# The layer norm ahead of the MLP folded into the MLP's first product, in a hybrid decoder step on eight cores

## The diff under test

The weight is applied before the product and everything else of the norm after it. With w and b the norm's weight and bias, norm(r) W = rstd * ((r*w) W) - mean * rstd * (w W) + b W. So `act_s` takes r*w for the 36 tokens, made slab by slab as the `wo` slabs are turned, and its columns 36 and 37 (the place of the convolution's two tokens, no longer used) take b and w. The product of an `up` slab then has the rows (r*w) W, b W and w W, and the turning product, with `fold1` in the place of `fold`, multiplies by rstd on the diagonal, by -mean*rstd for the row of w and by 1 for that of b. Mean and rstd are made beside the first `up` slabs. The plan:

```diff
@@ plan @@
         waiting.append([1, ("evac", kind, j)])
-        waiting.append([2, ("turn", kind, j)])
+        waiting.append([FIRST_TURN if (kind, j) == ("up", 0) else 2, ("turn", kind, j)])
+        if kind in ("wo", "down"):
+            waiting.append([3, ("gather", kind, j)])
+        waiting.sort(key=lambda entry: entry[0])
...
     for j in range(NJ):
         slab("wo", j)
-    flush()
-    step(("norm", 1, 0))
-    for j in range(FT // ST):
+    slab("up", 0, between={3: over("stat", 0)})
+    slab("up", 1, between={0: over("stat", 1), 1: over("stat", 2), 2: over("stat", 3)})
+    slab("up", 2)
+    slab("up", 3, between={0: over("apply", 0), 2: over("apply", 1)})
+    slab("up", 4, between={0: over("apply", 2), 2: over("apply", 3)})
+    for j in range(5, FT // ST):
         slab("up", j)
```

`FIRST_TURN` is 5: `up` 0 is turned after the first unit of `up` 2. The gather of the mean is an entry of its own, one unit behind the turn. The rest, engine by engine:

```diff
@@ native, by_pool: POOL splits nothing any more @@
-    return (kind, j) != ("up", 0) and i % SU in NATIVE.get((kind, j), NATIVE_LATER.get(kind, ()))
+    return i % SU in NATIVE.get((kind, j), NATIVE_LATER.get(kind, ()))
@@ TensorE @@
                         if j == 0:
                             pe.wait_ge(x1_ready, i + 1)
+                            pe.wait_ge(cols_ready, 1)
...
+                    if (of, j) == ("up", 0):
+                        pe.wait_ge(scale_ready, 1)
+                    to_tokens = fold1 if of == "up" else fold
...
+                elif kind == "stat" and j == 1:
+                    pe.wait_ge(red_ready, 3)
+                    nc.tensor.matmul(take(1)[:, 0:TOK], mean_of[:, :], red[:, 0:TOK], start=True, stop=True).then_inc(var_full, 1)
@@ ScalarE @@
-                elif kind == "norm":
-                    rows = r if j == 1 else on
+                elif kind == "norm" or kind == "stat" and j == 0:
+                    rows, at = (r, 2) if kind == "stat" else (on, 4)
...
+                elif kind == "stat" and j == 2:
+                    act.wait_ge(v_ready, 1)
                     nc.scalar.activation(red_root[:, 0:TOK], var_own[:, :], ACT.Sqrt).then_inc(rstd_ready, 1)
-                    if j == 1:
-                        for n in range(NJ):
-                            kts = slice(ST * n, ST * (n + 1))
-                            act.wait_ge(row_ready, n + 1)
-                            nc.scalar.activation(act_s[:, kts, 0:TOK], r[:, kts, :], ACT.Copy).then_inc(xhi1_ready, 1)
@@ VectorE, at the turn of a wo slab, after r @@
+                        if of == "wo":
+
+                            dve.wait_ge(r_ready, j + 1)
+                            w_col = par[:, P_L1W + ST * j:P_L1W + ST * (j + 1)].unsqueeze(2)
+                            tt(rw[:, kts, :], r[:, kts, :], w_col.to_broadcast([P, ST, TOK]), ALU.mult).then_inc(rw_ready, 1)
+                            dve.wait_ge(rw_ready, j + 1)
+                            nc.vector.tensor_copy(act_s[:, kts, 0:TOK], rw[:, kts, :]).then_inc(x1_hi, 1)
+                            dve.wait_ge(x1_hi, j + 1)
+                            tt(act_s[:, kts, LOW:LOW + TOK], rw[:, kts, :], act_s[:, kts, 0:TOK].bitcast(F32), ALU.subtract)\
+                                .then_inc(x1_ready, 1)
@@ VectorE: stat 0 (mean, deviations), stat 1 (sum of squares), stat 2 (variance) are the norm's operations; stat 3 @@
+                    step(ts(rstd[:, :], twice[:, 0:TOK], 0.5, None, ALU.mult))
+                    step(tt(shift[:, :], mean[:, :], rstd[:, :], ALU.mult))
+                    tt(fold1[:, :], fold[:, 0:TOK], rstd[0:rows, :], ALU.mult)
+                    step(tt(fold1_t[:, :], fold[:, CONV:CONV + TOK], shift[0:rows, :], ALU.mult))
+                    step(tt(fold1[:, :], fold1[:, :], fold1_t[:, :], ALU.add))
+                    tt(fold1[:, :], fold1[:, :], fold[:, CONV + TOK:CONV + 2 * TOK], ALU.add).then_inc(scale_ready, 1)
+                elif kind == "apply":
+                    kts, shape = slice(ST * j, ST * (j + 1)), [P, ST, TOK]
+                    w_col, b_col = (par[:, at + ST * j:at + ST * (j + 1)].unsqueeze(2) for at in (P_L1W, P_L1B))
+                    step(tt(r[:, kts, :], r[:, kts, :], w_col.to_broadcast(shape), ALU.mult))
+                    step(tt(r[:, kts, :], r[:, kts, :], rstd[:, None, :].to_broadcast(shape), ALU.mult))
+                    step(tt(r[:, kts, :], r[:, kts, :], b_col.to_broadcast(shape), ALU.add))
@@ POOL, after the last gb unit @@
+                    pool.wait_ge(half_done, 2 * UNIT_OF["gb", NJ - 1, SU - 1] + 2)
+                    for at, col in ((TOK, P_L1B), (TOK + 1, P_L1W)):
+                        nc.gpsimd.tensor_copy(act_s[:, :, at:at + 1], par[:, col:col + KT].unsqueeze(2)).then_inc(cols_hi, 1)
+                    pool.wait_ge(cols_hi, 2)
+                    for at, col in ((TOK, P_L1B), (TOK + 1, P_L1W)):
+                        ins = nc.gpsimd.tensor_tensor(act_s[:, :, LOW + at:LOW + at + 1], par[:, col:col + KT].unsqueeze(2),
+                                                      act_s[:, :, at:at + 1].bitcast(F32), ALU.subtract)
+                    ins.then_inc(cols_ready, 1)
```

More of the change, by code:

```diff
@@ L506, in load_half @@
                     if last in SPLIT_OF:
[L507 removed]
+                        sp.wait_ge(lo_ready, SPLIT_OF[last] + 1)
                     else:
@@ L1046, in split_low, with deviations @@
                         .then_inc(lo_ready, 1)
+            def deviations(rows):
+                for half in range(2):
+                    kts = slice(KT // 2 * half, KT // 2 * (half + 1))
+                    tt(rows[:, kts, :], rows[:, kts, :], mean[:, None, :].to_broadcast([P, KT // 2, TOK]), ALU.subtract)\
+                        .then_inc(dev_ready, 1)
             def twice_root(out, near, square):
@@ L1306, in _ @@
                     nc.vector.tensor_reduce(mean[:, :], g[0][:, 0:ST * TOK].rearrange("p (t n) -> p n t", n=TOK), axis=AX_X,
                                             op=ALU.add).then_inc(mean_ready, 1)
-                    dve.wait_ge(mean_ready, j)
+                    dve.wait_ge(mean_ready, 1)
                     dve.sem_inc(g_free[0], 1)
-                    for half in range(2):
-                        kts = slice(KT // 2 * half, KT // 2 * (half + 1))
-                        tt(rows[:, kts, :], rows[:, kts, :], mean[:, None, :].to_broadcast([P, KT // 2, TOK]), ALU.subtract)\
-                            .then_inc(dev_ready, 1)
@@ L1396, in _ @@
                 kind, j, i = item
-                if kind == "norm" and j == 1:
-                    split_low(BESIDE_NORM)
                 if kind == "conv_state":
```

144 lines of the change are left out of this document (73 added, 71 removed).

## What the kernel has to compute

```python
def layer_norm(x, w, b):
    xf = x.astype(jnp.float32)
    mu = jnp.mean(xf, axis=-1, keepdims=True)
    var = jnp.mean(jnp.square(xf - mu), axis=-1, keepdims=True)
    y = (xf - mu) * lax.rsqrt(var + EPS)
    return (y * w.astype(jnp.float32) + b.astype(jnp.float32)).astype(x.dtype)
...
        mix, cs, gs = token_mixer(h, conv_states[l], gla_states[l], n_lead, w_in[l], conv_w[l],
                                  w_a2[l], b_a2[l], gn_w[l], w_o[l])
        h = layer_norm(ALPHA * h + mix, ln1_w[l], ln1_b[l])
        f = jnp.square(jax.nn.relu(h @ w1[l])) @ w2[l]
        h = layer_norm(ALPHA * h + f, ln2_w[l], ln2_b[l])
```

## Baseline

| | us |
|---|---|
| median of 3 runs | 969.35 (968.85 to 971.73) |
| the profiled execution | 970.89 |
| its span, slowest core (6) | 969.1 |
| spans of the eight cores | 955.3 to 969.1 |

### Its profile

How to read it: one execution, slowest core, us unless ns; L and a number is a source line. 1 busy time by engine, 2 the same in 40 slices (tenths; PEclk the granted TensorE clock), 3 DMA queues, 4 the chain that set the end, 5 groups by cost and what they waited for, 6 DMA issues and landing times.

```text
span 969.1 us, 9838 instructions; the slowest of 8 cores (955.3 to 969.1 us)
## 1 busy us (share of the span) xinstructions
PE 860.8 (89%) x3502; PEld 528.9 (55%) x3502; DVE 610.2 (63%) x723; ACT 522.8 (54%) x601; POOL 49.6 (5%) x90
## 2 busy tenths in 40 slices
PE   6999998899999999979887688998888888888894
PEld 4655766767777665344445455554555534444442
DVE  5386488667667656656677675555566655555555
ACT  1464757455555655545567565555555555454552
POOL 2000000000000000010300110000010000000000
PEclk9999999999999999989987778989899998999998
DMA  9899899889999988998999969999999999999992
GB/s 278 289 308 296 264 303 304 256 283 332 298 339 300 325 242 275 318 324 294 331 316 338 316 219 307 334 330 338 319 353 334 335 333 316 329 336 333 329 340 99
DMA packets 82081, 295.90 MB, mean 305 GB/s; under 512 B 9221, under 2 KB 10020, under 8 KB 82032
## 3 DMA queue, kind: packets, MB, share of 16 engines
q1 hardware_dynamic: 80560, 290.26, 91.3%
q0 software_dynamic: 1472, 5.01, 1.5%
HBM read 292.54 MB, written 2.69 MB: 305 GB/s over the span
## 4 chain that ended last, share of the span: by engine, by line
PE 42%; DMA 36%; DVE 12%; ACT 7%; issue 3%; SPq 1%; ACTq 0%; DVEq 0%
DMA raw<-in_w 35%; PE dbank L590 12%; DVE w_lo L1045 8%; PE dbank L593 7%; PE dbank L594 7%; ACT w_hi L839 5%; PE tbank L706 3%; PE dbank L651 2%; PE dbank L653 2%; PE dbank L652 2%; PE g L611 1%; PE g L788 1%; DMA x_pre<-in_x_pre 1%; PE g L618 1%; PE g L766 1%
## 5 line engine op out<-in xcount | busy, mean ns | idle before, releaser
L1045 DVE TENSOR_TENSOR w_lo<-raw,w_hi 128x1024 fp32r<-128x1024 f32 x410 | 493.3, 1224 | 290.3 <-ACT w_hi L839 285.0
L839 ACT ACTIVATE w_hi<-raw 128x1024 fp32r<-128x1024 f32 x412 | 430.1, 1057 | 284.8 <-DMA raw<-in_w 258.7
L593 PE MATMUL dbank<-w_hi,act_s 128*102 128x512 f32 x480 | 215.0, 448 | 17.5 <-DVE w_lo L1045 9.9
L594 PE MATMUL dbank<-w_lo,act_s 128*102 128x512 f32 x480 | 196.3, 409 | 0.0
L590 PE MATMUL dbank<-raw,act_s 128*102 128x512 f32 x384 | 175.8, 602 | 0.0
L593 PE MATMUL dbank<-w_hi,big 128*102 128x512 f32 (+1 forms) x240 | 108.0, 450 | 27.9 <-DVE w_lo L1045 25.8
L593 PEld LDWEIGHTS dbank<-w_hi,act_s 128*102 128x102 f32 x480 | 84.0, 175 | 67.9 <-issue 21.5
L590 PEld LDWEIGHTS dbank<-raw,act_s 128*102 128x102 f32 x384 | 65.1, 172 | 85.8 <-issue 81.4
L594 PEld LDWEIGHTS dbank<-w_lo,act_s 128*102 128x102 f32 x480 | 84.2, 175 | 32.7 <-issue 7.8
L594 PE MATMUL dbank<-w_lo,big 128*102 128x512 f32 (+1 forms) x240 | 98.1, 409 | 0.0
L593 PEld LDWEIGHTS dbank<-w_hi,big 128*102 128x102 f32 (+1 forms) x240 | 41.7, 174 | 76.8 <-DVE w_lo L1045 51.9
(11 more groups left out here) (229 smaller groups left out, 554.3 us busy)
## 6 DMA issues: line engine op xcount, KB each, us to landing
raw<-in_w SPq DMA_DIRECT2D x544, 512.0 KB, 10.6
raw<-in_w_vs SPq DMA_DIRECT2D x4, 512.0 KB, 10.3
z<-in_s POOLq DMA_DIRECT2D x4, 512.0 KB, 10.8
out_gla_s<-z POOLq DMA_DIRECT2D x4, 512.0 KB, 7.6
x_pre<-in_x_pre SPq DMA_DIRECT2D x4, 480.0 KB, 10.4
mask_core<-in_masks POOLq DMA_DIRECT2D x1, 380.5 KB, 8.4
x_own<-in_x_own SPq DMA_DIRECT2D x1, 304.0 KB, 3.2
out_y<-on SPq DMA_DIRECT2D x4, 72.0 KB, 1.7
```

The lines of the kernel that those rows point to most:

```text
L593: nc.tensor.matmul(bank[0:n, :], tokens[:, kt, :], hi[:, cols], start=first, stop=False)
L594: ins = nc.tensor.matmul(bank[0:n, :], tokens[:, kt, :], lo[:, cols], start=False, stop=last)
L839: nc.scalar.activation(w_hi[:, p % PARTS, :], raw[:, hf % RAW, :], ACT.Copy).then_inc(hi_ready, 1)
L1045: tt(w_lo[:, p % PARTS, :], raw[:, hf % RAW, :], w_hi[:, p % PARTS, :].bitcast(F32), ALU.subtract)\
```

## Timing with the edit

Run time went down by 0.53%.

The changed kernel took a median of 965.1 us (964.2 to 967.57, 7 runs) against 971.01 us for the kernel before in the runs beside it. The ratio of the means of the two sets is 0.9947, 95% interval 0.9931 to 0.9963 (that of the medians would be 0.9939). In some executions the cores of one die show a lower clock and take several per cent longer; no ratio here counts them. On the 969.35 us that the prediction started from this is 964.2 us, so 5.1 us were won. Forecast were 7.5 us (961.9) in a range of 958.2 to 966.3: the sign is as forecast, the size is two thirds of it, and the time is nearer to that of rival A (965.4) than to the forecast.

The account below looks back on a forecast made before the run. The prediction took the weights' transfer to bound the kernel, with a hole at the second norm. 8.0 us won less 0.5 us for the new wait gave 7.5 us: from 969.35 to 961.9 us, range 958.2 to 966.3.

Parts of the forecast that it names:

- rival A: Waiting for the statistics keeps native units' slots too long in up 1 and up 2: 4 us lost, 965.4 us; chance 0.13.
- What bounds the kernel: In the wo and up stages the weights' transfer, DMA share 1.00; between them, 548 to 600 us, a hole at 0.80.
- Step 1: Second norm off the path between wo and up: stretch 548 to 600 at full rate, summed by core pairs, 8.0 us saved.
- Step 2: POOL's splitting goes and the last unit of up 0 becomes native: all beside the transfer, 0 us.
- step 4: Statistics between the slabs of up 0 and up 1: TensorE held 6.4 us, cost 0.5 us, between 0 and 1.5.
- Step 3: Three more VectorE operations per wo slab, gather product a unit later: covered by the transfer, 0 us.
- Step 5: Other waits in the up stage (scale_ready, turning product of up 0, bias and weight columns, their applying to r): 0 us.
- B: A core pair's transfer sum is fixed, so closing both holes wins nothing: 969.35 us; chance 0.08 with other no-change endings.
- C: TensorE stays at its lower clock in the up stage, 2.5 us lost a slab: slower, 976.9 us; chance 0.05.
- The signs named in advance: 548 to 600: share 0.98 or more, no TensorE idle over 7 us, dip at most 1 us; later rates 331 to 337.

Follow-up runs that it names:

- up1_split: The changed kernel with unit 3 of up 0 and of up 1 split instead of native; ratio 0.9904 to the kernel before.
- no_stats: The changed kernel without the second norm's statistics (rstd set to 1), so it does not compute the norm; ratio 0.9908 to the kernel before.
- stats_later: The changed kernel with TensorE's gather of the variance two units later and other statistics and turns moved later; ratio 0.9923 to the kernel before.
- only_up1_split: The changed kernel with unit 3 of up 1 alone split, that of up 0 left native; ratio 0.9916 to the kernel before.
- later_split: The changed kernel with later statistics and unit 3 of up 0 and up 1 split; ratio 0.9923 to the kernel before.
- warm: The changed kernel with 24 unused products ahead of TensorE's wait for the reduction; ratio 0.9927 to the kernel before.
- after_raw8: The changed kernel with 8 slots of raw instead of 9; ratio 1.0074 to the kernel before.

## Review

### Why the forecast was right in its sign and its gain 2.4 us too high

**What bounds the kernel (right).** The DMA share is 1.00 on both sides of the hole in all kernels with nine slots, and the order of the times is by and large that of the shortfalls. TensorE stood 7.0 us in `up1_split` and cost nothing. (Rows 2 have a 6 and a 9 at slices 24 and 25, not a 6 and an 8; nothing hangs on it.)

**Step 1, the norm off the path, 8.0 us (right in size).** Five kernels have no hole (`no_stats`, `stats_later`, `up1_split`, `only_up1_split`, `later_split`); the mean of their ratios is 0.9915, on 969.35 us 8.2 us. The sum by pairs is thus the better of the two that stood there: by core 6's own rows it would have been 10.7. The slowest core was not to be had from it: core 2, forecast at 961.1, ended at 950.6, and core 1 was the slowest at 962.4.

**Step 2, the native unit, 0 us (right here, for a reason not given).** It is true that it lies beside the transfer while nothing stands ahead of it. Alone in the kernel before it costs 6.7 us. The prediction took the hole as already counted whole, and had no price for a native unit behind a stall; what it then took in step 4 was too small.

**Step 3, VectorE in the `wo` stage and the gather, 0 us (right, within 0.3%).**

**Step 4, the new wait, 0.5 us (this is the step that failed; 3.1 us by the times, 4.5 by the shortfall).** The mean without a hole is 0.9915, the changed kernel is at 0.9947: 0.0032 of 969.35, 3.1 us. By the times alone this is loose, as only `up1_split` of the five (to 0.9926) is clear of the changed kernel (from 0.9931); the shortfalls, -0.2 to 0.3 against 4.5 us, leave no doubt that the hole is there.

The chain was as predicted, and the wait too: 5.9 us on core 1 where 6.4 were reckoned (5.2 to 8.4 on the eight cores). Taking the cast at 546.63 as the zero (the landing of unit 2 of `up` 0), the gather came at 19.3 instead of 18.1, the native unit began at 26.2 instead of 22.5, and its first slot was free at 28.1; reckoned were 23.7, or 26.7 with 3 us for the lower clock. Of these 4.4 us 1.2 are the later reduction, 2.5 the lower clock, which lasted for all the 16 products, and 0.7 a row read wrongly: with two records for each native product, half a unit took 1.9 us and not 1.2. The half was kept 13.7 us on core 1 and 12.4 on the mean of the cores. The prediction's figures with the lower clock, 12.6 for six us of it and 13.8 for all the way, were near enough.

What failed is what this was held to cost. The prediction let the loss begin at zero when a half is kept longer than the other eight take, put at 12.6 us, and grow from there: 0.5 us, between 0 and 1.5. Kept 12.4 us, the half cost 4.5 us of shortfall; kept 10.8 us in `warm`, where no core loaded the slot after the last landing, it still cost 2.6. Two errors are in the rows. The other eight had landed after 11.8 us on the mean (11.1 on core 1), not 12.6, and not by a higher rate: on core 1 3.58 MB moved at 341 GB/s between 561.0 and 571.5, of the 4.19 MB of eight halves, so some 0.6 MB of them had been moved before the kept half was reported landed. And an issue does not end the hole at once: on core 1 over 2 us passed from SyncE's issue to the first bytes, and in all nothing moved for 5.5 us. How the 4.5 us divide among these and the thin queue beside the gap (303, 164 and 107 GB/s in the slices before it) is not shown.

**Step 5 (right).** `scale_ready` was never waited for in the changed kernel: the turning product of `up` 0 came at 578.14, and VectorE's last of the nine operations ended at 572.28.

**The rivals.** A came true in kind: the native unit's slots were kept too long. That its time (965.4) is near the measured one (964.2 on the same base) is in part luck, as it counted two units, in `up` 1 and `up` 2, each kept 2 us over the point. The mean was not over the point, and splitting the unit of `up` 1 alone closed the hole. A held a chance of 0.13, too little for a case whose price the forecast itself put just at the point. B is excluded by the five kernels without a hole. C is excluded for this kernel by the granted clock, 0.95 in 600 to 800.

**The signs named in advance.** A share of 0.98 or more in 548 to 600 was missed (0.87 to 0.94), and so was the dip of at most 1 us (5.5 on core 1); TensorE's wait of some 6 us was there, but on four cores it was over the 7 us named as the limit. The rates of 600 to 800 stayed, at 332 to 336. The share fell below 0.95 as for A, while SyncE's longest wait was 8.2 to 9.6 us on the cores and not over 12.

### What to carry to other kernels

Where a transfer is at its limit on both sides of a stall, the gain of removing the stall is the transfer that it cost, read from rate rows of all cores and summed over those that share a memory, not the idle time of the engine that stood. When a barrier is broken up into steps among other work, look on each in-order engine at what stands right behind the step that waits: here one unit whose buffers only TensorE can release brought back half of the hole, and moving the wait by two units, or letting another engine release those buffers, removed it (0.9904 for `up1_split`, the fastest measured, against 0.9947). And where a margin comes out as nil, the other side of it is the forecast's equal. A ring of buffers does not lose only from the moment at which it is dry: here the loss was there with a slot loaded again 1.3 us before the last landing (`warm`), and not with 5.5 us (`stats_later`).

### What the runs showed of the hardware

- While one core of a pair was dry, the other's DMA engines moved up to 426 GB/s against 331 to 334 with both busy (core 1, 566 to 569.5 us). This is as the Trainium skill has it (HBM Reference, Specifications (TRN2): two cores share a memory, and one alone reaches about 425 GB/s); the paired figure of that page, about 358, was reached in no long stretch here. The second core of a pair ran out sooner: the other eight halves had landed 11.8 to 13.2 us after the kept one on the cores whose gap came first (0, 2, 5, 6), and 11.1 to 11.7 us on their partners.
- A load issued with the queue empty or nearly so moved its first bytes 0.9 to 2.7 us after its issue: 2.4 to 2.7 us on cores 1, 3 and 4 of the changed kernel, 0.9 to 1.2 on the five others. How long the queue had been idle does not tell which. Core 0 of `after_raw8` had moved nothing for over 3 us, and its load, issued at 587.99, moved its first bytes at 588.9 (slices of 0.1 us from 586 on):

```profile
587.99 0.33 SPq L507 DMA_DIRECT2D raw<-in_w  x1
```

```profile
GB/s 0 0 0 0 0 0 0 0 0 0 0 0 0 0 0 0 0 0 0 0 0 0 0 0 0 0 0 0 0 205 123 123 164 41 0 123 287 164 41 41
```

- The median from issue to landing over the whole of the changed kernel is 10.6 us; a load is 1.57 us of transfer, so most of this time it waits behind others.
- TensorE was at its lower level (0.50 granted in 564 to 572, 1.2 GHz) after 5.9 us without work and stayed there for 6 us of products at the pitch of 0.43, then 0.96 in 572 to 576; with 24 products put into the gap it stayed at 1.00.
